# Pre-norm gains moved from the turned activations into the weight split

**Trace summary.** One profiled execution on the slowest core, in us unless ns is written; L12 is line 12 of the kernel. 1 busy time (PEld: TensorE's weight loads), 2 busy tenths in 40 slices (PEclk: granted clock), 3 DMA queues, 4 the chain that ended last, 5 costly groups with the idle time before them and its releaser, 6 DMA issues.

```text
span 1556.1 us, 28198 instructions
## 1 busy us (share of the span) xinstructions
PE 1445.1 (93%) x11538; PEld 1398.7 (90%) x11538; DVE 951.2 (61%) x1370; ACT 707.9 (45%) x1154; POOL 245.2 (16%) x213
## 2 busy tenths in 40 slices
PE   3799897879999999999898999999999988899998
PEld 3788697779999999999888999999999987899998
DVE  7999636646664466654775665646665466565544
ACT  5332034435443354444545644536445354554442
POOL 6944300000220001100310111101111010111100
PEclk9799966789999999999999999999999999999999
DMA  6233242034555545555333355554555551245551
GB/s 249 108 109 136 84 144 82 1 122 155 186 187 193 196 156 187 202 190 190 136 139 136 129 179 184 200 193 160 188 189 203 190 188 55 82 163 189 203 189 56
DMA packets 36527, 242.24 MB, mean 156 GB/s; under 512 B 4176, under 2 KB 5328, under 8 KB 8784
## 3 DMA queue, kind: packets, MB, share of 16 engines
q1 hardware_dynamic: 34560, 235.55, 42.2%
q10 hardware_dynamic: 1872, 5.33, 1.0%
HBM read 239.58 MB, written 1.05 MB: 155 GB/s over the span
## 4 chain that ended last, share of the span: by engine, by line
PE 79%; DVE 15%; ACT 3%; issue 2%; DMA 1%; DVEq 0%; ACTq 0%
PE ps L1784 47%; PE ps L1824 25%; DVE wlo L988 4%; PE ps L2025 2%; PE ps L1999 1%; DVE alo L1333 1%; PE ps L1954 1%; ACT whi L572 1%; PE ps L2015 1%; DMA xT<-in_x 1%; DVE zz L1127 1%; DVE sS L1211 1%; ACT junk L739 0%; ACT pP L700 0%; DVE yr L1311 0%
## 5 line engine op out<-in xcount | busy, mean ns | idle before, releaser
L988 DVE TENSOR_TENSOR wlo<-raw,whi 128x1024 fp32r<-128x1024 f32 (+1 forms) x434 | 513.9, 1226 | 307.0 <-ACT whi L572 306.9
L1784 PE MATMUL ps<-ahi,whi 128*128 128x256 f32 x2112 | 603.0, 286 | 44.6 <-DVE wlo L988 18.0
L572 ACT ACTIVATE whi<-raw 128x1024 fp32r<-128x1024 f32 (+1 forms) x434 | 426.9, 1032 | 434.0 <-PE ps L1784 237.4
L1784 PE MATMUL ps<-alo,whi 128*128 128x256 f32 x2112 | 598.4, 283 | 0.0
L1784 PE MATMUL ps<-ahi,wlo 128*128 128x256 f32 x2112 | 597.7, 283 | 0.0
L1784 PEld LDWEIGHTS ps<-ahi,whi 128*128 128x128 f32 x2112 | 405.1, 192 | 53.0 <-issue 18.9
L1784 PEld LDWEIGHTS ps<-alo,whi 128*128 128x128 f32 x2112 | 405.7, 192 | 0.7 <-issue 0.7
L1784 PEld LDWEIGHTS ps<-ahi,wlo 128*128 128x128 f32 x2112 | 404.3, 191 | 0.0
L1722 POOL TENSOR_TENSOR hlo<-fh,hhi 128x256 f32 (+3 forms) x104 | 86.0, 827 | 755.1 <-ACT hhi L806 542.5
L1393 DVE TENSOR_TENSOR fa<-ps,r 128x512 f32<-128x512 f32 x104 | 71.9, 692 | 173.7 <-PE ps L1784 173.5
L1824 PE MATMUL ps<-whi,hhi 128*128 128x256 f32 x960 | 149.5, 278 | 0.0
(11 more groups left out here) (337 smaller groups left out, 1475.6 us busy)
## 6 DMA issues: line engine op xcount, KB each, us to landing
raw<-in_w_gu SPq DMA_DIRECT2D x88, 1024.0 KB, 4.8
raw<-in_w_fd SPq DMA_DIRECT2D x44, 1024.0 KB, 4.8
raw<-in_w_up SPq DMA_DIRECT2D x16, 1024.0 KB, 4.8
raw<-in_w_dn SPq DMA_DIRECT2D x16, 1024.0 KB, 4.8
raw<-in_w_ret SPq DMA_DIRECT2D x13, 1024.0 KB, 4.8
raw<-in_w_mg SPq DMA_DIRECT2D x8, 1024.0 KB, 4.9
raw<-in_w_o SPq DMA_DIRECT2D x8, 1024.0 KB, 6.7
raw<-in_w_mem SPq DMA_DIRECT2D x4, 1024.0 KB, 4.8
```

The costliest lines, as they stand in the source:

```text
L572: nc.scalar.activation(whi[:, m % SPL, c], raw[:, n % RAW, c], ACT.Copy).then_inc(S("w_hi"), 1)
L988: ins = tt(wlo[:, m % SPL, c], raw[:, n % RAW, c], whi[:, m % SPL, c].bitcast(F32), ALU.subtract)
L1784: ins = mm(dst, lhsT, rhs, start=k == 0 and p == 0, stop=k == kt - 1 and p == len(pairs) - 1)
```

**Starting point.**

| what | value |
|---|---|
| time, median of 3 | 1552.32 us (1551.95 to 1555.35) |
| the profiled execution | 1557.93 us, its span 1556.1 us |
| TensorE matmul busy | 1445.1 us (93%) |
| VectorE busy | 951.2 us (61%) |
| ScalarE busy | 707.9 us (45%) |
| GpSimd busy | 245.2 us (16%) |
| mean granted TensorE clock | 0.953 |
| low split L988 | 434 operations, 513.9 us |
| high split L572 | 434 operations, 426.9 us |
| gain copies to `ahi` L752 / `alo` L1333 | 112 each, 29.6 / 29.5 us |
| chain that ended last | PE 79%, DVE 15%, ACT 3% |

**Task.**

```python
def rms_norm(x, g):
    xf = x.astype(jnp.float32)
    y = xf * lax.rsqrt(jnp.mean(xf * xf, axis=-1, keepdims=True) + NORM_EPS)
    return (y * g.astype(jnp.float32)).astype(x.dtype)
...
x = x + jnp.square(jax.nn.relu(h2 @ w_up[l])) @ w_down[l]
...
x = x + FFN_RES_WEIGHT * rms_norm(swiglu(rms_norm(x, ng[0]), ffn_w_gu[l, 0], ffn_w_down[l, 0]), ng[1])
h = rms_norm(x, ng[2])
```

**Change tried.** The gains of the pre-norms are taken out of the activations and multiplied into the weights. For the units of `w_up`, `w_gu`, `w_ret` and `w_mla` the split is made per input tile `k`: eight 128x256 operations on each engine in place of two of 128x1024, with the gain of that tile as a per-partition factor. Other units (`w_dn`, `w_fd`, `w_o` and those of the first mixer) are split as before. In a transition `ahi` and `alo` are each written in four operations of 128x512 without a factor, and VectorE takes them in the order (0,0), (1,0), (0,1), (1,1), with TensorE's wait by groups of four tiles.

```diff
--- before.py
+++ after.py
@@ -447,6 +447,14 @@
 
         def pre_gain(q):
             return V["norm2"] if q == 0 else V["ng"][:, 8 * PRE_GAIN[q]:8 * PRE_GAIN[q] + 8]
+
+        def unit_gain(n):
+
+            name, c = UNITS[n][:2]
+            if name == "w_gu":
+                return pre_gain((1, 3, 4, 6)[c // FF2_T])
+            q = {"w_up": 0, "w_ret": 2, "w_mla": 5}.get(name)
+            return None if q is None else pre_gain(q)
         SMALL = dict(tabs=[(tabs, "tabs")], mem=[(yT, "mem")], bc=[(BC, "bc")],
                      small=[(pe_kv, "pe_kv"), (cw2, "cw2"), (wg24, "w_g24")],
                      nsa=[(alibi, "alibi"), (alibc, "alibc"), (maskc, "maskc"), (xr, "xt")],
@@ -567,9 +575,16 @@
                 act.wait_ge(S(f"w_in{n % RAW}"), at_round(16 * (n // RAW + 1), i, 16))
                 if m >= SPL:
                     act.wait_ge(S("unit_split_done"), at_round(m - SPL + 1, i, RAW))
+                gain = unit_gain(n)
                 for h in range(2):
                     c = slice(h * cols // 2, (h + 1) * cols // 2)
-                    nc.scalar.activation(whi[:, m % SPL, c], raw[:, n % RAW, c], ACT.Copy).then_inc(S("w_hi"), 1)
+                    if gain is None:
+                        ins = nc.scalar.activation(whi[:, m % SPL, c], raw[:, n % RAW, c], ACT.Copy)
+                    else:
+                        for k in range(4 * h, 4 * h + 4):
+                            c = slice(k * T, k * T + T)
+                            ins = nc.scalar.activation(whi[:, m % SPL, c], raw[:, n % RAW, c], ACT.Copy, scale=gain[:, k:k + 1])
+                    ins.then_inc(S("w_hi"), 1)
 
             def ensure(m, n):
                 while ns[0] <= m and ns[0] < last_split and SPLITS[ns[0]] <= n + RAW:
@@ -747,11 +762,9 @@
 
                 def high(t, h):
                     act.wait_ge(S("x_tr"), 4 * q + 2 * t + h + 1)
-                    for i in range(4):
-                        k = 4 * h + i
-                        ins = nc.scalar.activation(ahi[:, k, t * P:t * P + P], PS[turned(t, h)][:, i * P:i * P + P], ACT.Copy,
-                                                   scale=pre_gain(q)[:, k:k + 1])
-                    ins.then_inc(S("t_hi"), 1)
+                    nc.scalar.activation(ahi[:, 4 * h:4 * h + 4, t * P:t * P + P],
+                                         PS[turned(t, h)][:, :].rearrange("p (k t) -> p k t", k=4), ACT.Copy)\
+                        .then_inc(S("t_hi"), 1)
 
                 if post:
                     squares_y(0)
@@ -982,10 +995,17 @@
             def lo(m, i, cols):
 
                 n = SPLITS[m]
+                gain = unit_gain(n)
                 for h in range(2):
                     c = slice(h * cols // 2, (h + 1) * cols // 2)
                     dve.wait_ge(S("w_hi"), at_round(2 * m + h + 1, i, 2 * RAW))
-                    ins = tt(wlo[:, m % SPL, c], raw[:, n % RAW, c], whi[:, m % SPL, c].bitcast(F32), ALU.subtract)
+                    if gain is None:
+                        ins = tt(wlo[:, m % SPL, c], raw[:, n % RAW, c], whi[:, m % SPL, c].bitcast(F32), ALU.subtract)
+                    else:
+                        for k in range(4 * h, 4 * h + 4):
+                            c = slice(k * T, k * T + T)
+                            ins = stt(wlo[:, m % SPL, c], raw[:, n % RAW, c], gain[:, k:k + 1],
+                                      whi[:, m % SPL, c].bitcast(F32), ALU.mult, ALU.subtract)
                 ins.then_inc(S("w_lo"), 1)
 
             def ensure(m, n):
@@ -1328,12 +1348,11 @@
 
                 def low(t, h):
                     dve.wait_ge(S("t_hi"), 4 * q + 2 * t + h + 1)
-                    for i in range(4):
-                        k, s = 4 * h + i, slice(t * P, t * P + P)
-                        ins = stt(alo[:, k, s], PS[turned(t, h)][:, i * P:i * P + P], pre_gain(q)[:, k:k + 1],
-                                  ahi[:, k, s].bitcast(F32), ALU.mult, ALU.subtract)
-                        if t:
-                            ins.then_inc(S("t_lo"), 1)
+                    part = slice(4 * h, 4 * h + 4), slice(t * P, t * P + P)
+                    ins = tt(alo[:, part[0], part[1]], PS[turned(t, h)][:, :].rearrange("p (k t) -> p k t", k=4),
+                             ahi[:, part[0], part[1]].bitcast(F32), ALU.subtract)
+                    if t:
+                        ins.then_inc(S("t_lo"), 1)
 
                 if post:
                     dve.wait_ge(S("in_gain"), 16 * (pi + 1))
@@ -1349,13 +1368,12 @@
                     scale_y(0)
                     sum_y(1)
                     scale_y(1)
-                    low(0, 0)
                 else:
                     plain_y(0)
                     plain_y(1)
-                    low(0, 0)
+                low(0, 0)
+                low(1, 0)
                 low(0, 1)
-                low(1, 0)
                 low(1, 1)
                 dve.wait_ge(S("x_root"), q + 1)
                 chain(nc.vector.reciprocal(r[:, T:T + TT], st[:, :, 6]))
@@ -1861,7 +1879,7 @@
                     old_residual(1)
                     new_term(1, 0)
                     new_term(1, 1)
-                return lambda k: pe.wait_ge(S("t_lo"), 8 * q + k + 1)
+                return lambda k: pe.wait_ge(S("t_lo"), 2 * q + k // 4 + 1) if k % 4 == 0 else None
 
             def token_roots(q):
                 pe.wait_ge(S("diag"), q + 1)
```

**Outcome.** The edit cost 2.1% of the run time.

The changed kernel took 1587.32 us (median of 4 runs, 1584.7 to 1589.89), the kernel before 1553.39 us (4 runs, one more than in the table of before, 1551.95 to 1555.35). The ratio is 1.0213, with a 95% interval of 1.0191 to 1.0235: slower by about 34 us.

The account below looks back on a forecast made before the run. TensorE, nearly always busy at 5.65 us per gate/up unit, bounds the feed-forward loops before; the ScalarE-VectorE chain exceeds that after. Sum: 1552 + 22 (gate/up) + 10 (`w_up`) + 5 (retention, latent) - 3 (transitions) = 1586 us, range 1568 to 1601.

Parts of the forecast that it names:

- the mechanism: Feed-forward loops: longer splits stretch the chain of ScalarE and VectorE waiting for each other past TensorE's 5.65 us; slower 0.88.
- The chain of a gate/up unit: Gate/up loops: chain grows by 1.58 to 5.93 us, 0.28 over TensorE's period; some 80 of 88 units pay, 22 us.
- The `w_up` loop: `w_up` loop: only 0.83 us of idle time, so about 14 of 16 units pay 0.75 us, 10 us.
- Retention and latent stretches: Retention and latent stretches: VectorE is more loaded there, put at 5 us more.
- The transitions: Between stages: 4 wide operations in place of 16 on each engine shorten TensorE's 13.2 us wait for `alo`; 3 us gained.
- the longer second split: After transitions: the second unit's split, now longer, takes back most of what the shorter transitions give, leaving 3 us gained.
- The other side: Split's extra time stays inside 1.31 us of idle time, transitions give back up to 13 us: 1541 us; faster 0.08.

**Why the prediction was right.**

Predicted were 1586 us, in a range of 1568 to 1601, with slower at 0.88; measured were 1587.32 us. The way and the mechanism held: **the main cause of the loss is that the split of a unit, done in eight 128x256 operations with a factor on each of two engines in place of two of 128x1024, lengthens a circle in which ScalarE and VectorE wait for each other, so that this circle and not TensorE sets the pace.** With 1024-wide operations, the factor kept, the kernel took 1546.86 us against 1554.8 before; with plain splits and the new transitions it took 1547.25, with the new split and the old transitions 1596.49. In the feed-forward loops, taking ScalarE's copy out of the circle alone left the gate/up period at 5.77 us and the time at 1589.2, as GpSimd then ran beside VectorE's low split and lengthened it; with GpSimd moved out of VectorE's way too, all operations kept, that period was back from 5.80 to 5.65 us and the time was 1574.35 us. What was left is mostly the retention stretch, 229.6 us against 216.7 before, where no run took the circle apart.

The terms of the sum were less good than their total:

- **The chain of a gate/up unit** (high split, low split, hidden product, copy of that). The prediction put it at 4.35 us before and 5.93 after; it came to 5.79 to 5.80 in most units. The ends of the split were right (the product was expected 4.95 us after the high split's start, and came 4.92 after: 599.13 to 604.05). Off was that I counted the last copy at its full 0.42 us: the next operation of ScalarE starts 0.32 us after the copy's start, as successive operations of one engine overlap when neither waits. These 0.14 us in all are little against 5.93 but half of the excess of 0.28. With that, and with fewer units paying (16 to 18 of 22 in a loop; the first ones run on slack), 22 us became 10.5.
- **The `w_up` loop.** 10 us were predicted, from 0.75 for 14 units; it was 6.9, from 0.62 for about 12; most of the difference is the same overlap.
- **Retention and latent stretches.** 5 us were predicted without a count; they took 10.6 and 3.5 us more. In proportion this is the term that was mis-sized most. The trace of before already showed ScalarE and VectorE in a circle of 7.4 us in the retention stretch, with no wait for TensorE in it that could take up the longer split; it lengthened to 8.9 us. Six of VectorE's evacuations in a row came 1.1 to 1.6 us further apart than before, 8.5 us in all (47.25 us became 55.74), which that trace would have let one forecast.
- **The transitions.** 3 us were predicted as a gain; alone, with plain splits, the new transitions gave 7.6 us by the medians, with an interval of the ratio of 0.9897 to 0.9961. TensorE's waits for `alo` fell from 13.2 to 6.1 us, and the granted clock no longer fell to 0.50 for 3.4 us near two of the transitions, a cost that the prediction left out (about 1.6 us each, an estimate). That the longer second split takes most of the gain back held where it can be read: from the first matmul that turns the residual to the first evacuation of the next loop, at the two transitions ahead of the `w_up` and the first gate/up loop, 15.7 us before became 12.7 with plain splits, but 14.7 in the full change. The medians are too coarse for it: they give the new transitions 9.2 us with the new split too (1596.49 to 1587.32), and of the 8.1 us between those two profiled executions 4.3 lie ahead of the first transition.

So the loops were over-priced by 15 us, and this met stretches that were under-priced by 9 and a net of smaller ones, among them 3.4 us of TensorE's rate. That the sum came within 2 us of the measured time is luck, though the mechanism and the way were not; the measured loop terms were a half and two thirds of the predicted ones. The other side that the prediction named was 1541 us, if the longer split fitted in the 1.31 us of idle time and the transitions gave back up to 13 us (1552 less 13 is 1539). It didn't fit with eight operations; with two wide ones, which do fit, the kernel took 1546.86 us.

**What to carry to other kernels.**

- Engines that are 45 and 61% busy can still set the pace: follow the circle (who waits for whom from one unit to the next), sum it, and compare it with the bottleneck's period. The slack was 1.3 us of 5.65 here; eight small operations for two on each of two engines took 1.55 (from the high split's start to the product's, 3.37 us became 4.92).
- When the forecast is the difference of two near numbers, step from start to start of successive operations, as their durations overlap, and look for stretches with no slack at all, which pay in full.
- A wait taken away can let another engine start earlier and slow the very operation that was to be relieved. Look at that operation's duration in the new trace before the theory is dropped.

**What the runs showed of the hardware.**

- A per-partition factor cost ScalarE 93 ns in a 128x1024 operation: 1144 against 1051 ns. The Trainium skill, ScalarE: Activation LUTs, "What ACT_TABLE_LOAD costs", gives about 93 ns for a `[128,1]` pointer operand; the trace agrees, with these numbers.
- One 128x256 operation of VectorE's low split took 998 ns in place of 479 while GpSimd's 128x256 subtraction (0.74 us) ran.
- After a start for which it had waited, TensorE began its second matmul 0.22 us after the first (609.98 to 610.20), where steady ones follow at 0.12.
- At the same granted clock TensorE ran its matmuls at two rates, for a whole stretch each. Two stretches of one kernel, the one with wide operations and a factor (from:to, length, busy time and number of matmuls, granted clock, DMA share, GB/s):

```profile
600.00:610.00 10.00, 10.00 (x87) 1.00 0.51 191
930.00:940.00 10.00, 10.00 (x91) 1.00 0.55 203
```

A unit took 5.65 us at the one and 5.44 at the other, under the same instructions. The stretches with `w_dn` and `w_fd` changed rate from kernel to kernel (the `w_dn` stretch was at 5.44 before and at 5.65 after, the last `w_fd` the other way), which is 0.21 us times 16 or 11 units: 3.4 or 2.3 us. Between the two profiled executions, before and after, it makes a net 3.4 of the 28.5 us. What picks the rate was not found; the 34 us of loss are well clear of it.
